# A tuned two-block transformer kernel: in the interleaved attention loop, TensorE's transposes and weighings move from behind the projection half of a step to directly behind the scores of the next step

**Trace summary.** The page is one execution under the profiler, slowest core; times in us unless marked ns, Lnnn a source line. Parts: engine busy times, 40 slices in busy tenths (PEclk is TensorE's granted clock), DMA queues, the critical chain, the costliest instruction groups (busy, mean ns, idle before and its releaser), DMA issues.

```text
span 1587.7 us, 19738 instructions
## 1 busy us (share of the span) xinstructions
PE 1570.1 (99%) x7812; PEld 1256.7 (79%) x7812; DVE 852.3 (54%) x1288; ACT 604.2 (38%) x967; POOL 643.7 (41%) x289
## 2 busy tenths in 40 slices
PE   8999999999999999999999999999999999999998
PEld 6876767788887788787887788888888888888887
DVE  3447585675223556552235755477687772534525
ACT  5624443664333532223222344653234332222223
POOL 3533223354841444443443343344335444444441
PEclk9999999999999999999999999999999999999999
DMA  5532121243541268873333234221243233333331
GB/s 167 173 93 65 56 67 54 80 122 102 174 134 40 80 199 276 276 254 86 107 101 108 82 103 135 76 71 55 67 146 107 81 104 94 93 101 99 93 97 63
DMA packets 268990, 177.75 MB, mean 112 GB/s; under 512 B 8329, under 2 KB 247083, under 8 KB 268644
## 3 DMA queue, kind: packets, MB, share of 16 engines
q1 hardware_dynamic: 254860, 147.20, 31.2%
q10 hardware_dynamic: 13480, 27.18, 4.9%
q0 software_dynamic: 560, 2.12, 0.4%
HBM read 171.72 MB, written 4.76 MB: 111 GB/s over the span
## 4 chain that ended last, share of the span: by engine, by line
PE 95%; DVE 2%; ACT 2%; issue 1%; DMA 0%; SPq 0%; ACTq 0%; DVEq 0%
PE ps L1220 57%; PE ps L1232 13%; PE ps L1246 7%; PE ps L1381 3%; PE ps L1395 2%; PE ps L1386 2%; PE ps L1552 1%; PE ps L1445 1%; PE ps L1533 1%; PE ps L1431 1%; PE ps L1419 1%; PE ps L1315 1%; PE ps L1468 1%; PE ps L1454 1%; PE ps L1619 0%
## 5 line engine op out<-in xcount | busy, mean ns | idle before, releaser
L631 POOL TENSOR_TENSOR WL<-raw,WH 128x1024 fp32r<-128x1024 f32 (+2 forms) x272 | 629.6, 2317 | 918.3 <-ACT WH L668 918.0
L668 ACT ACTIVATE WH<-raw 128x1024 fp32r<-128x1024 f32 (+2 forms) x272 | 276.0, 1015 | 733.6 <-PE ps L1220 547.7
L1220 PE MATMUL ps<-hH,WH 128*128 128x512 f32 x688 | 171.5, 391 | 0.0
L1220 PE MATMUL ps<-hL,WH 128*128 128x512 f32 x688 | 170.0, 389 | 0.0
L1220 PE MATMUL ps<-hH,WL 128*128 128x512 f32 x688 | 169.9, 389 | 0.0
L1220 PEld LDWEIGHTS ps<-hH,WH 128*128 128x128 f32 x688 | 128.3, 188 | 30.2 <-issue 4.0
L1220 PEld LDWEIGHTS ps<-hL,WH 128*128 128x128 f32 x688 | 129.2, 188 | 26.9
L1220 PEld LDWEIGHTS ps<-hH,WL 128*128 128x128 f32 x688 | 129.2, 188 | 26.8
L1232 PE MATMUL ps<-hH,WH 128*128 128x512 f32 x288 | 119.3, 414 | 0.1
L1232 PE MATMUL ps<-hH,WL 128*128 128x512 f32 x288 | 113.0, 392 | 0.0
L1232 PE MATMUL ps<-hL,WH 128*128 128x512 f32 x288 | 112.7, 391 | 0.0
(11 more groups left out here) (563 smaller groups left out, 2731.8 us busy)
## 6 DMA issues: line engine op xcount, KB each, us to landing
raw<-in_w_in_dram SPq DMA_DIRECT2D x64, 512.0 KB, 3.6
raw<-in_w_mlp_dram SPq DMA_DIRECT2D x64, 512.0 KB, 3.8
raw<-in_w_gate_up_dram SPq DMA_DIRECT2D x44, 512.0 KB, 3.8
ada_w<-in_w_ada_dram ACTq DMA_DIRECT2D x40, 512.0 KB, 5.2
raw<-in_w_out_dram SPq DMA_DIRECT2D x16, 512.0 KB, 4.0
raw<-in_w_ckv_dram SPq DMA_DIRECT2D x16, 512.0 KB, 3.8
raw<-in_w_down_dram SPq DMA_DIRECT2D x16, 448.0 KB, 3.7
raw<-in_w_cq_dram SPq DMA_DIRECT2D x8, 512.0 KB, 4.4
```

Of the source, the lines that this page charges most:

```text
L631: pool.tensor_tensor(WL[un.slot][:, 0:s_.kt, 0:n], raw[un.slot][:, 0:s_.kt, 0:n], WH[un.slot][:, 0:s_.kt, 0:n].bitcast(F32), ALU.subtract) ...
L668: act.activation(WH[un.slot][:, 0:s_.kt, 0:n], raw[un.slot][:, 0:s_.kt, 0:n], ACT.Copy).then_inc(high_done, 1)
L1220: ins = pe.matmul(dst, w[un.slot][:, q, 0:m], a[:, q, :], start=(k == 0), stop=(k == 3 * kt - 1))
```

**Starting point.**

| | us |
|---|---|
| median of 3 runs | 1588.80 |
| the profiled execution | 1589.53 |
| its span, first to last instruction | 1587.7 |
| TensorE busy | 1570.1 (99%) |
| VectorE, GpSimd, ScalarE busy | 852.3, 643.7, 604.2 |
| granted TensorE clock, mean | 0.998 of full speed |
| the attention loop, in the span | 103.57 to 300.20 |

**Reference program.**

```python
z = rmsnorm(x, norm_mix_g) @ w_in          # q, k, v of both attentions, and two gates
# attention A: 4 heads, two score maps each, q/k width 64, v width 128, mask by chunks of 64
sc = einsum('bqhcd,bkhd->bchqk', qi, k) * scale ; sc = where(mask, sc, NEG)
p = softmax(sc)
attn = p[:, 0] - lam * p[:, 1]
o = einsum('bhqk,bkhd->bqhd', attn, v)     # then a norm of each head
# attention B: 8 heads of width 64, a learned bias by distance
sc = einsum('bqhd,bkhd->bhqk', qi, kb) * scale + bias ; p = softmax(sc)
o = einsum('bhqk,bkhd->bqhd', p, vb)
merged = sigmoid(ga) * (ya @ w_up_a) + sigmoid(gb) * (yb @ w_up_b)
```

**Modification.** Only TensorE's order within the loop changes. The transposes and weighings of a step come ahead of the half, directly behind the scores, and they are those of item g-3, not g-2:

```diff
                     pe.matmul(bank(6), ones[:], tmp[h][:], start=True, stop=True).then_inc(head_mm, 1)
-                un, part = half_at(g)
-                if un:
-                    half(un, part, hH, hL)
-                if 0 <= g - 2 < AB:
-                    turn_ab(g - 2)
-                m = g - 2
+                if 0 <= g - 3 < AB:
+                    turn_ab(g - 3)
+                m = g - 3
                 if m >= ST and m % ST == 1 and m // ST <= A_HEADS:
                     weigh_a(m // ST - 1)
                 if m > A_ITEMS and (m - A_ITEMS) % 8 == 0:
                     weigh_b((m - A_ITEMS) // 8 - 1)
+                un, part = half_at(g)
+                if un:
+                    half(un, part, hH, hL)
```

**Predicted.** TensorE, busy in all 196.63 us of the loop, was taken as the bound. Terms -1.0 + 3.5 + 1.0 = +3.5 on a base of 1588.8 gave 1592.3 us, range 1589.8 to 1594.3 (the forecast's own 1591.3 to 1593.4).

**Effect.** New time over old: 1.0019, so close to no change.

The changed kernel takes **1591.94 us** (median; 1590.76 to 1593.37), the kernel before 1589.21 (1586.56 to 1589.87), 20 executions of each on the same chips. The ratio is 1.0019, with a 95% interval of 1.0013 to 1.0025: slower, by 0.2%. The forecast was 1592.3. The profiled execution of the changed kernel took 1591.03 us (span 1589.2); that of the kernel before 1589.53 (1587.7).

What follows compares the result with a forecast made beforehand.

Steps and rivals of the forecast that it cites:

- Term 2: Head steps 22, 26, 30, 34: back-to-back transposes on bank 7 wait for ScalarE's copy, +0.76 or +0.98 each, +3.5 us.
- All four waits: Sign in the changed kernel's profile: TensorE waits for `attB` L803 four times, 0.5 to 0.9 each as idle.
- the bound with one more copy ahead of each: Upper bound at the head steps: ScalarE not free when transposes end, another copy of 0.38 to 0.60, 5.5 in all.
- Term 3: Step 16: scores directly behind the half wait for VectorE's eviction of the last q and k unit, +1.0 us.
- The lower bound, 0.8: Low end of step 16's price, with VectorE starting at 170.11 and a hand-over of 0.05.
- Term 1: Switches between kinds of matmul in 25 swapped steps without the head matmul: -0.05 a step, about -1.0 us.
- Loads of T hide under S: Rival: transposes' weight loads hide under scores; ordinary switches become -0.13 x 25 = -3.2, time 1590.1; chance 0.13.
- Not slower by an unpaid switch: Rival: 64x64 tiles to transposes costs neither emptying nor load; 25 swaps give 7.5 back, 1585.8; chance 0.05.
- A wait more: Rival: ScalarE's copy delays the next exponential or is late at head steps; sum +7, 1595.8; chance 0.09.

Runs made afterwards that it cites:

- e1: Changed kernel with transposes put back ahead of the scores at the four head steps (22, 26, 30, 34) only; 1587.92 us, ratio 0.9994 to the kernel before.
- e3: Changed kernel with transposes and weighing put back ahead of the scores at step 16 only; 1589.97 us, ratio 1.0010 to the kernel before.
- e4: Changed kernel with the old order put back at the four head steps and step 16; 1586.57 us, ratio 0.9989 to the kernel before.
- e5: Kernel before with the changed order only at steps 16, 22, 26, 30 and 34; 1593.33 us, ratio 1.0024 to the kernel before.
- e2: Changed kernel with the head matmul moved behind the first transposes at head steps, between the two transposes; 1588.26 us, ratio 0.9997 to the kernel before.
- e7: Kernel before with its 16 small 8-column matmuls split, eight behind unit 4 and eight behind unit 6 of `dn1`; 1595.44 us, ratio 1.0041.

**Why the prediction was right.**

**The account.** Start-to-start distances in the changed kernel give each term, and e1, e3, e4 and e5 each isolate one:

| term | predicted | timeline of the changed kernel | by undoing it |
|---|---|---|---|
| 1, ordinary swapped steps | -1.0 | -1.43 (the remainder) | -1.32 (e4) |
| 2, four head steps | +3.5 | +3.46 | +3.44 (e1), +3.44 (e3 to e4) |
| 3, step 16 | +1.0 | +0.85 | +0.76 (e3) |
| sum in the loop | +3.5 | +2.88 | |

**Term 2** held in each part. T(19) and T(20) took 1.22 to the half. Without a wait they are 0.22 (the forecast's price for two blocks) and 0.24 (196.93 to 197.17 in the kernel before): +0.76, as predicted. With four blocks T(23) and T(24) took 1.61 to the weighing (209.57 to 211.18), against 0.44 and 0.20 (208.98 to 209.18 before): +0.97, predicted 0.98. All four waits appear, 0.56 and 0.78 as idle (forecast 0.5 to 0.9). ScalarE was idle for 1.18 ahead of the copy, so the bound with one more copy ahead of each was never near. The mechanism was isolated by e2: a full matmul between the two hides nearly all of it.

**Term 3** had the right mechanism and was 0.15 too large. The eviction started 0.42 behind the start of the half's last matmul (169.38 to 169.80), not the 0.49 taken from ScalarE's hand-over the earlier trace rows, and the scores 0.06 behind its end (169.80 + 0.69 = 170.49, 170.55), not 0.15 from ScalarE to TensorE. Both hand-overs were taken from another engine's rows. The lower bound, 0.8, was worked out with VectorE at 170.11 and a hand-over of 0.05, which was nearly it.

**Term 1** was negative and small, as forecast. S of 384 keys takes 0.80 to T (143.78 to 144.58) and of 512 keys 1.02 (147.94 to 148.96): T behind S costs the same emptying of the array as a half does. H ahead of S takes 2.94 (145.00 to 147.94), forecast 2.93. Four blocks take 0.42 to the half; the forecast's 0.53 - 0.18 + 0.08 was 0.43. So the load cost 0.07 there (0.42 against 0.53 - 0.18 = 0.35), and 0.06 with one block (0.08 to the half, against 0.24 - 2 x 0.11 = 0.02), not 0.08. So -0.055 a step was measured (e4) where -0.05 was forecast; 24 such steps give -1.32, where the text had rounded 25 to -1.0. The further 0.11 of the remainder is left to the five steps with waits, whose switches changed too; no run parts it from them. T to H with two blocks, for which the forecast gave 0.13 plus up to 0.1, took 0.20 (119.12 to 119.32).

The Trainium skill, "TensorEngine Tiling (Array Packing)", section "Key Properties", says that a change of tiling mode drains TensorE. The new rows agree, now for the pair that the trace of before did not have: 0.80 for 384 keys ahead of T, 0.81 ahead of a half.

**The rivals.** *Loads of T hide under S*: ruled out by the load's 0.17 gap at 170.93 and by the 0.06 to 0.07 that it costs. It asked for -0.13 a step, and -0.055 was measured. *Not slower by an unpaid switch*: the switch is paid, 0.80. It is true all the same that the idea of the change gains; in e4, which keeps it where nothing waits, the loop is 1.32 shorter than before. *A wait more*: the trace shows no sixth wait; from the end of item g-2's exponential to the A scores of step g there are 2.8 us or more in the swapped steps (shortest at step 4, 115.92 to 118.74).

**The total.** 3.5 on the loop was 0.6 too much, 0.15 of it from term 3 and 0.43 from term 1. The profiled spans differ by less still (1.5), mostly for the half-clock stretch of the kernel before, which the forecast took as a constant. The medians differ by 2.73, near the loop's 2.88, but they mix executions with and without a loss of clock in unknown shares, so that agreement is partly luck. So is the closeness of the total: the forecast added 3.5 to 1588.80, the median of three runs, and that of twenty is 1589.21. The base was 0.41 too low and the slip 0.77 too high, which leaves 0.36.

**What to carry to other kernels.**

On an engine that is busy throughout, price a reordering from start-to-start distances of pairs that the trace has, and then look not at the step that is typical but at those that lack a part: here four steps without a half and one at a change of phase brought +4.2 against -1.3 from the rest (e5, e4). Two operations on one buffer need the consumer's whole round trip of work between them (start to copy 0.42 or 0.64, copy 0.38 or 0.60, 0.15 back); one full matmul of 0.86 was enough for two blocks and about 0.1 short for four (e2). Before an order is given up, exempt the steps that wait: e4 takes all five waits away with one tuple, and leaves a loop 1.32 shorter than before.

**What was not expected of the hardware.**

- The granted clock fell to half for some 3.4 us, soon behind 1.95 us of 8-column matmuls, with TensorE busy in the records throughout, and not in every kernel: 0.57 over 904 to 908 before, 1.00 in the changed kernel. It cost 1.6 us, more than half of what the change did. What brings it about is not shown.
- The first weight load of transposes behind 64x64 tiles costs 0.06 to 0.07, that of a full 512-column matmul 0.10, with the same 0.17 gap ahead of it.
- VectorE's hand-overs, in the one place read (step 16), were shorter than ScalarE's: 0.42 from TensorE and 0.06 back, against 0.49 and 0.15.
- Two like VectorE operations took 0.88 in one kernel and 2.62 in another beside a GpSimd subtraction of 2.45; that the two hinder each other is the likely reading, and was not tested. Other rows point the same way: three operations of 8 columns took 2.25 in e7 beside the subtraction (VectorE from 909.36, GpSimd from 909.39) and 0.32 before with GpSimd idle (907.68), and in the kernel before the add L2274 took 1.52 where a subtraction was under way (912.27), 0.69 in the changed kernel where it was just ending (914.79).
